# Tile-by-tile staging of x, other placements in the opening, and three turns in the sliding-window attention of a hybrid layer on eight cores

## The edit

x_stage is laid out tile by tile, so that each partition of a tile of x is one run of 4 KB and not eight of 512 B. The eight squares of the first piece are summed half on VectorE, half on TensorE, those of the second wholly on TensorE (DVE_SUMS); square_sums holds one piece at a time. The lows of the third piece go from VectorE to GpSimd, where those of the fourth were (LO_FIRST). The zeros of q16 are written at the start of GpSimd's program. The sliding-window scores of a row are 3 x 64 keys for each of two query blocks; they are now stored side by side, and the three 128-column pieces are turned (before, four, of 64 zeros each in two), the middle one holding both halos; the halo tile of the values is stored twice, each with zeros in the rows of the other. OPENING, ORDER, LOADS, POOL_LO and POOL_HI are new.

```diff
+DVE_SUMS = [KT // 2, 0] + [KT] * 9
-LO_FIRST = 3
+LO_FIRST = 2
-L_A, L_B = NFOX, NFOX + 2 * P + 1
+L_A, L_B = NFOX, NFOX + 1 + 3 * DH
 OPENING (its first steps)
-    ("sq", 0, 0), ("sum", 0, 0), ("ss", 0), ("root", 0), ("split", ("v", 0)), ("part_lo", ("v", 0)), ("norm", 0),
-    ("split", ("v", 1)), ("hi", 0), ("part_lo", ("v", 1)), ("lo", 0), ("sq", 1, 0), ("sum", 1, 0),
-    ("split", ("v", 2)), ("part_lo", ("v", 2)), ("split", ("v", 3)), ("part_lo", ("v", 3)), ("ss", 1),
-    ("job_hi", ("v", 0, 0)), ("root", 1), ("norm", 1), ("job", ("v", 0, 0)), ("split", ("k", 0)),
-    ("part_lo", ("k", 0)), ("evac", ("v", 0, 0)), ("hi", 1), ("lo", 1), ("split", ("k", 1)), ("part_lo", ("k", 1)),
-    ("job", ("v", 0, 1)), ("sq", 2, 0), ("take", ("v", 0, 0)), ("sq", 3, 0), ("sum", 2, 0), ("take", ("v", 0, 1)),
-    ("sum", 3, 0), ("job", ("v", 1, 0)), ("evac", ("v", 0, 1)), ("evac", ("v", 1, 0)), ("split", ("k", 2)),
-    ("prepare",), ("part_lo", ("k", 2)), ("split", ("k", 3)), ("part_lo", ("k", 3)), ("ss", 2), ("root", 2),
+    ("hi", 0), ("split", ("v", 1)), ("part_lo", ("v", 1)), ("lo", 0), ("sq", 1, 0), ("split", ("v", 2)),
+    ("part_lo", ("v", 2)), ("split", ("v", 3)), ("part_lo", ("v", 3)), ("ss", 1), ("job_hi", ("v", 0, 0)),
+    ("root", 1), ("norm", 1), ("job", ("v", 0, 0)), ("split", ("k", 0)), ("hi", 1), ("lo", 1), ("part_lo", ("k", 0)),
+    ("sq", 2, 0), ("evac", ("v", 0, 0)), ("split", ("k", 1)), ("split", ("k", 2)), ("part_lo", ("k", 1)),
+    ("job", ("v", 0, 1)), ("sq", 3, 0), ("sum", 2, 0), ("take", ("v", 0, 0)), ("take", ("v", 0, 1)), ("sum", 3, 0),
+    ("job", ("v", 1, 0)), ("evac", ("v", 0, 1)), ("root", 2), ("prepare",), ("part_lo", ("k", 2)),
+    ("split", ("k", 3)), ("ss", 2), ("evac", ("v", 1, 0)), ("evac", ("k", 0, 0)), ("norm", 2), ("take", ("v", 1, 0)),
...
 LOADS = [
-    ("x", 0), ("w", 0), ("w", 3), ("data",), ("w", 1), ("x", 1), ("w", 2), ("x", 2), ("w", 4), ("w", 5), ("w", 6),
-    ("x", 3), ("w", 7), ("x", 4), ("shapes",), ("w", 8), ("w", 10), ("w", 9),
+    ("x", 0), ("w", 0), ("data",), ("w", 2), ("w", 1), ("x", 1), ("w", 3), ("x", 2), ("w", 4), ("w", 6), ("w", 5),
+    ("x", 3), ("shapes",), ("w", 7), ("w", 10), ("x", 4), ("w", 9), ("w", 8),
 ]
 POOL_LO = [
-    ("gate", 0, 1), ("gate", 1, 0), ("gate", 1, 2), ("k", 1), ("k", 2), ("k", 3), ("q", 0, 0), ("q", 1, 0),
-    ("q", 1, 3), ("v", 0), ("v", 1), ("v", 3), ("va",),
+    ("gate", 0, 0), ("gate", 1, 0), ("gate", 1, 2), ("k", 1), ("k", 2), ("k", 3), ("ka",), ("q", 0, 0), ("q", 0, 2),
+    ("q", 1, 0), ("q", 1, 3), ("v", 0), ("v", 3),
 ]
 POOL_HI = [
-    ("gate", 0, 1), ("k", 1), ("k", 2),
+    ("gate", 0, 1), ("k", 2), ("ka",), ("q", 1, 0), ("q", 1, 1), ("va",),
 ]
...
-    xs = place("x_stage", [P, 2, KT, PW], F32)
+    xs = place("x_stage", [P, 2, 2, KT, P], F32)
...
+        L_SINK = (L_A, L_B + 3 * DH)
+        L_KEYS = (slice(L_A + 1, L_B), slice(L_B, L_B + 3 * DH))
+        L_TURN = (L_A + 1, L_A + 1 + P, L_A + 1 + 2 * P)
-        SWA_UNITS = ((0, 0), (0, 2), (1, 2), (1, 1))
+        SWA_UNITS = ((0, 0, 0), (0, 2, 1), (1, 3, 1), (1, 1, 2))
...
-                    sp.dma_start(xs[:, x_buffer(p), :, x_columns(p)], x_tiles[PIECES[p][0]]).then_inc(x_first[p], 16)
+                    sp.dma_start(xs[:, x_buffer(p), x_at(p)], x_tiles[PIECES[p][0]]).then_inc(x_first[p], 16)
...
             pool.memset(eps[:, :], EPS).then_inc(prepared, 1)
+            pool.wait_ge(prepared, 2)
+            for odd, _rows, other in halves():
+                chain(pool.memset(q16[other, 0, 1, odd * H // 2:(odd + 1) * H // 2, :], 0.0))
+                chain(pool.memset(q16[other, 1, 1, :, :].rearrange("p (i b) n -> p i b n", b=2)[:, :, odd, :], 0.0))
             pool.wait_ge(consts_loaded, 16)
...
                 if st[0] == "prepare":
-                    wait(pool, h_lo, done[0])
-                    wait(pool, w_lo_pool, done[1])
-                    wait(pool, w_hi_pool, done[3])
-                    wait_split(pool, ("v", 3))
-                    for odd, _rows, other in halves():
-                        chain(pool.memset(q16[other, 0, 1, odd * H // 2:(odd + 1) * H // 2, :], 0.0))
-                        chain(pool.memset(q16[other, 1, 1, :, :].rearrange("p (i b) n -> p i b n", b=2)[:, :, odd, :], 0.0))
                     pool.wait_ge(shapes_loaded, 48)
...
-                    n = P * len(GROUPS[g]) if g < SWA else 4 * P
+                    n = P * len(GROUPS[g]) if g < SWA else 3 * P
...
                 if st[0] == "sum":
                     _, p, i = st
                     dve.wait_ge(squared, tiles_before(p) + i + 1)
-                    if p >= 2 and i == 0:
-                        dve.wait_ge(summed, p - 1 if p < FIRST else p)
+                    if p and i == 0:
+                        dve.wait_ge(summed, p)
...
                 if st[0] == "ss":
                     p = st[1]
-                    pe.wait_ge(sq_summed, tiles_before(p + 1))
                     if p >= 2:
                         pe.wait_ge(normed_h, KT * (p - 1))
-                    pe.matmul(factor_bank(p)[:, 0:piece_width(p)], ones[:, :], ssq[:, x_columns(p)], start=True, stop=True
-                              ).then_inc(summed, 1)
+                    w, by_dve = piece_width(p), DVE_SUMS[p]
+                    if by_dve < KT:
+                        pe.wait_ge(squared, tiles_before(p + 1))
+                    for i in range(len(PIECES[p])):
+                        for k in range(by_dve, KT):
+                            ins = pe.matmul(factor_bank(p)[:, i * P:(i + 1) * P].rearrange("p (a n) -> p a n", a=2), ones[:, :],
+                                            squares_of(p, i)[:, :, k, :], start=k == by_dve, stop=k == KT - 1 and not by_dve)
+                    if by_dve:
+                        pe.wait_ge(sq_summed, sum(len(PIECES[q]) for q in range(p + 1) if DVE_SUMS[q]))
+                        ins = pe.matmul(factor_bank(p)[:, 0:w], ones[:, :], ssq[:, 0:w], start=by_dve == KT, stop=True)
+                    ins.then_inc(summed, 1)
```

More of the change, by code:

```diff
@@ L94 @@
 V_ONE, V_LO, V_W = DH, DH + 2, 2 * DH + 2
-L_A, L_B = NFOX, NFOX + 2 * P + 1
-L_W = NFOX + 2 * (2 * P + 1)
+L_A, L_B = NFOX, NFOX + 1 + 3 * DH
+L_W = NFOX + 2 * (3 * DH + 1)
 BC = {}
@@ L140 @@
 ORDER = [
[L141 to L150, removed]
+    ("evac", 2, 1), ("pt", 2, 1), ("exp", 2, 3), ("pt", 2, 2), ("pt_lo", 2, 0), ("bias", 1, 3), ("gated", 2, 1),
+    ("evac", 2, 2), ("exp", 2, 4), ("pt", 2, 3), ("exp", 2, 5), ("pt", 2, 4), ("split", 2, 1), ("pt_lo", 2, 1),
+    ("PV", 2, 0), ("T", 2, 2), ("S", 1, 4), ("S", 1, 5), ("job", 2, 2), ("T", 2, 3), ("bias", 1, 4), ("bias", 1, 5),
+    ("pt_lo", 2, 2), ("max", 1, 0), ("gated", 2, 2), ("part_lo", 2, 1), ("evac", 2, 3), ("exp", 1, 0),
+    ("split", 2, 2), ("S", 0, 0), ("job", 2, 3), ("job", 1, 0), ("T", 2, 4), ("PV", 2, 1), ("part_lo", 2, 2),
+    ("pt_lo", 2, 3), ("y_sum", 3, 0), ("exp", 1, 1), ("split", 2, 3), ("part_lo", 2, 3), ("pt_lo", 2, 4),
+    ("bias", 0, 0), ("gated", 2, 3), ("pt", 2, 5), ("split", 1, 0), ("exp", 1, 2), ("evac", 1, 0), ("pt", 1, 0),
+    ("PV", 2, 2), ("YT", 4, 0), ("S", 0, 1), ("T", 2, 5), ("PV", 2, 3), ("PV", 2, 4), ("T", 1, 0), ("y", 4, 0),
+    ("S", 0, 2), ("y_hi", 4, 0), ("bias", 0, 1), ("pt_lo", 2, 5), ("part_lo", 1, 0), ("gated", 1, 0), ("S", 0, 3),
+    ("job", 1, 1), ("bias", 0, 2), ("y_lo", 4, 0), ("T", 1, 1), ("PV", 2, 5),
 ]
@@ L164 @@
-    ("lo", 2), ("job", ("k", 0, 1)), ("evac", ("k", 0, 1)), ("take", ("v", 1, 1)), ("lo", 3), ("hi", 3),
-    ("sum", 4, 0), ("sq", 4, 1), ("sum", 4, 1), ("take", ("k", 0, 1)), ("job", ("k", 0, 2)), ("evac", ("k", 0, 2)),
-    ("take", ("k", 0, 2)), ("split", ("q", 1, 0)), ("part_lo", ("q", 1, 0)), ("root", 4), ("job", ("k", 0, 3)),
[3 rows of a table removed]
-    ("split", ("q", 1, 2)), ("sq", 5, 0), ("evac", ("v", 2, 1)), ("sum", 5, 0), ("sum", 5, 1), ("take", ("v", 2, 1)),
[3 rows of a table removed]
-    ("split", ("q", 1, 3)), ("part_lo", ("q", 1, 3)), ("norm", 5), ("job", ("v", 4, 1)), ("job", ("v", 5, 0)),
@@ L175 @@
[L175 to L179, removed]
[11 rows of a table removed]
@@ L191 @@
[L191 to L195, removed]
@@ L196 @@
-    ("twice", ("q", 0, 1)), ("split", ("ka",)), ("evac", ("q", 0, 1)), ("take", ("q", 0, 1)), ("sum", 9, 0),
[4 rows of a table removed]
[L201 to L204, removed]
@@ L205 @@
-    ("twice", ("q", 0, 3)), ("lo", 9), ("job", ("v", 13, 1)), ("evac", ("v", 13, 1)), ("take", ("q", 0, 3)),
-    ("ss", 10), ("root", 10), ("job", ("k", 3, 0)), ("norm", 10), ("take", ("v", 13, 1)), ("take", ("k", 3, 0)),
-    ("job", ("k", 3, 1)), ("evac", ("k", 3, 0)), ("hi", 10), ("split", ("gate", 1, 0)), ("lo", 10),
-    ("evac", ("k", 3, 1)), ("evac", ("k", 3, 2)), ("evac", ("v", 15, 0)), ("evac", ("v", 14, 0)),
-    ("take", ("k", 3, 1)), ("take", ("k", 3, 2)), ("part_lo", ("gate", 1, 0)), ("job", ("k", 3, 2)),
[6 rows of a table removed]
@@ L216 @@
```

(95 more changed lines are left out.)

27 lines of the change are left out of this document (9 added, 18 removed), and 62 rows, old and new, of the table OPENING.

## The program it belongs to

```python
def hybrid_layer(x, w_in, b_in, sinks, rel_bias, w_br_a, w_br_b, w_out, g_pre, g_post):   # x (1, 2048, 1024) f32
    h = rms_norm(x, g_pre)
    z = jnp.einsum('bsd,dp->bsp', h, w_in) + b_in
    qa, ka, va, ga, qf, kf, vf, gf, fz, ma, mb = split_columns(z)
    ya = swa_sink_attention(qa, ka, va, sinks, rel_bias)      # 8 heads, 2 kv heads, dh 64; own and previous chunk of 64
    ya = ya * jax.nn.silu(ga)
    log_f = jax.nn.log_sigmoid(fz)
    yb = forgetting_attention(qf, kf, vf, log_f)              # 8 heads, causal over all 2048 rows, + c_t - c_s
    yb = yb * jax.nn.silu(gf)
    merged = (jax.nn.sigmoid(ma) * jnp.einsum('bsw,wd->bsd', ya, w_br_a)
              + jax.nn.sigmoid(mb) * jnp.einsum('bsw,wd->bsd', yb, w_br_b))
    out = jnp.einsum('bsd,de->bse', merged, w_out)
    return x + rms_norm(out, g_post)
```

## Where the time went without the edit

| | before |
|---|---|
| median of 3 runs | 410.15 us (408.25 to 459.35) |
| profiled execution, its own time | 408.73 us |
| its span in the trace, slowest core | 407.0 us (cores 405.1 to 407.0) |
| granted TensorE clock | 0.993 to 0.999 of full speed |
| TensorE (PE) busy | 368.2 us, 90% |
| VectorE (DVE) busy | 293.9 us, 72% |
| ScalarE (ACT) busy | 204.1 us, 50% |
| GpSimd (POOL) busy | 116.1 us, 29% |
| chain that ended last | PE 75%, DVE 10%, DMA 6%, issue 3% |

### Its profile

How to read it: one execution, slowest core, us unless ns; L and a number is a source line. 1 busy time by engine, 2 the same in 40 slices (tenths; PEclk the granted TensorE clock), 3 DMA queues, 4 the chain that set the end, 5 groups by cost and what they waited for, 6 DMA issues and landing times.

```text
span 407.0 us, 8479 instructions; the slowest of 8 cores (405.1 to 407.0 us)
## 1 busy us (share of the span) xinstructions
PE 368.2 (90%) x3307; PEld 285.6 (70%) x3307; DVE 293.9 (72%) x649; ACT 204.1 (50%) x370; POOL 116.1 (29%) x112
## 2 busy tenths in 40 slices
PE   0089697999999999999999998999999999899994
PEld 0068576746688558885686886898888988786661
DVE  1799968865679366675317487989989897777775
ACT  3544517363644336344315464566757767454633
POOL 0793924370400403315400365222122122000000
PEclk9999999999999999999999999999999999999999
DMA  6947261731051321110101648976566647858102
GB/s 177 317 138 194 93 171 43 217 99 57 2 157 52 88 69 53 53 52 2 52 2 27 145 125 229 227 200 166 178 192 159 168 139 245 279 164 245 60 2 103
DMA packets 31281, 52.28 MB, mean 128 GB/s; under 512 B 1770, under 2 KB 20874, under 8 KB 31242
## 3 DMA queue, kind: packets, MB, share of 16 engines
q1 hardware_dynamic: 31242, 51.74, 44.0%
HBM read 50.45 MB, written 1.28 MB: 127 GB/s over the span
## 4 chain that ended last, share of the span: by engine, by line
PE 75%; DVE 10%; DMA 6%; issue 3%; POOL 2%; ACT 2%; SPq 1%; DVEq 0%; POOLq 0%
PE bank L1458 36%; PE bank L1451 16%; PE bank L1431 5%; PE bank L1543 4%; PE bank L1558 4%; PE bank L1494 3%; DMA w_stage<-w_v 3%; DMA c_row<-forget_c 2%; DMA rel<-rel 1%; DVE h_own L1235 1%; DVE square_sums L1211 1%; DVE x_stage L1227 1%; POOL wk L939 1%; PE bank L1522 1%; PE bank L1523 1%
## 5 line engine op out<-in xcount | busy, mean ns | idle before, releaser
L1458 PE MATMUL bank<-h_own,w_ring 128*128 128x256 f16 (+1 forms) x792 | 92.9, 274 | 0.0
L1458 PEld LDWEIGHTS bank<-h_own,w_ring 128*128 128x128 f16 x792 | 76.7, 98 | 10.7
L1451 PE MATMUL bank<-wv,h_chunks 128*128 128x260 f16 x672 | 76.9, 274 | 1.3 <-issue 1.3
L1458 PE MATMUL bank<-h_chunks,wk 128*128 128x512 f16 (+1 forms) x384 | 74.2, 352 | 0.0
L1451 PEld LDWEIGHTS bank<-wv,h_chunks 128*128 128x128 f16 x672 | 65.7, 98 | 11.4 <-issue 1.6
L1458 PEld LDWEIGHTS bank<-h_chunks,wk 128*128 128x128 f16 x384 | 37.6, 98 | 33.6
L1216 DVE SCALAR_TENSOR_TENSOR w_ring<-w_stage,w_ring 128x1024 f16<-128x1024 f32 x35 | 45.8, 1307 | 11.4 <-ACT w_ring L1058 11.2
L929 POOL TENSOR_SCALAR w_ring<-w_stage 128x1024 f16<-128x1024 f32 x20 | 21.9, 1096 | 80.4 <-PE bank L1458 80.4
L1156 DVE SCALAR_TENSOR_TENSOR keys<-bank,bias,keys 64x512 f16<-64x512 f32 (+1 forms) x40 | 25.7, 643 | 25.6 <-ACT keys L992 25.0
L992 ACT ACTIVATE keys<-bank,bias 64x512 f16<-64x512 f32 (+1 forms) x40 | 23.8, 596 | 32.9 <-PE bank L1458 32.6
L1105 ACT ACTIVATE probs_t<-bank 128x512 f16<-128x512 f32 (+1 forms) x48 | 25.9, 541 | 25.2 <-PE bank L1543 25.1
(11 more groups left out here) (161 smaller groups left out, 621.1 us busy)
## 6 DMA issues: line engine op xcount, KB each, us to landing
w_stage<-w_p SPq DMA_DIRECT2D x42, 512.0 KB, 4.6
x_stage<-x_tiles SPq DMA_DIRECT2D x17, 512.0 KB, 6.5
c_row<-forget_c SPq DMA_DIRECT2D x8, 576.0 KB, 5.3
w_out_stage<-w_p SPq DMA_DIRECT2D x8, 512.0 KB, 5.8
c_row<-forget_c SPq DMA_DIRECT2D x8, 448.0 KB, 5.9
w_stage_keys<-w_p SPq DMA_DIRECT2D x4, 512.0 KB, 10.3
w_stage<-w_v SPq DMA_DIRECT2D x3, 520.0 KB, 10.6
x_own<-x_own SPq DMA_DIRECT2D x1, 1024.0 KB, 11.2
```

The lines of the kernel that those rows point to most:

```text
L1451: ins = pe.matmul(dst[:, 0:2 * VP], h_of(c, a)[:, k, t * P:(t + 1) * P], wv16[:, b, k, 2 * g * VP:2 * (g + 1) * VP], **flags)
L1458: ins = pe.matmul(dst[:, 0:n_cols], w[a][:, k, :], h_of(c, b)[:, k, 0:n_cols], **flags)
```

## Timing with the edit

New time over old: 1.029, so slower.

| | before | after |
|---|---|---|
| median | 409.88 us (4 runs) | 423.12 us (4 runs, 421.44 to 462.76) |
| ratio, with its 95% interval | | 1.029 [1.025, 1.033] |
| profiled execution, its own time | 408.73 us | 422.33 us |
| its span, slowest core | 407.0 us | 420.5 us |
| TensorE busy, slowest core | 368.2 us | 396.8 us |

What follows compares the result with a forecast made beforehand. The prediction took TensorE to bound the kernel. Gains of 1.5, 3 and 0.9 us summed to 5.4 us, less about 0.5 for added products and waits: 5 us, giving 404.5 us, between 400.5 and 409.

Steps and rivals of the forecast that it cites:

- TensorE bounds the kernel, and idle time in the opening is what can be won: Whole kernel: TensorE has work in all 45 us from 120 to 165 us; nearly all its idle time lies in the opening.
- Each product keeps its duration: All TensorE products: an assumption under every term, never written as one and given no size.
- about 0.5 us: TensorE: cost taken off the gain for the added products and for sums that now wait for the previous product.
- A first job earlier by 1 to 3 us, of which a low part moved to VectorE takes most back: 1.5 us together: Opening: second tile's sum leaves VectorE, second v panel's low part joins it; with longer x pieces, 1.5 us gained.
- 3 us for the k lows: Opening: GpSimd's wait for the shapes ends sooner, returning TensorE's 3.4 us wait before the k projections; 3 us counted.
- Nothing more out of the opening: Opening: no gain counted there beyond the 1.5 us around the first job and 3 us for the k projections.
- 0.9 us in the attention: Attention: three sliding-window turns per head instead of four, 0.11 us saved in each of eight heads.
- The strongest way to the other side: Opening and attention: new orders block an in-order engine, opening gains nothing, attention loses waits; 413 us, slower by over 2%: 0.06.

## Review

### Why the prediction was wrong

The main cause: in the kernel after, TensorE's granted clock falls from full speed to 0.81 of it at 27.5 to 28.5 us, and comes back after 161 us; in the profiled execution this met four cores, which took 418.2 to 420.5 us, while the others took 392.4 to 396.6 us. An execution in which two or more cores lose their clock in this way (a mean of about 0.93 or less) is called fallen. 12 of 12 executions of the kernel after had fallen, on two to eight cores, and 8 of 49 of the kernel before. The part of the change that brings it is the summing of the first two tiles' squares on TensorE: with these two sums put back on VectorE, and all else of the change kept, the kernel took 399.5 us, 0.976 [0.973, 0.980] of the time before, and none of 4 executions fell. With only the second tile's sum on TensorE it took 421.5 us and 8 of 8 fell, with only half of the first tile's 423.3 us and 6 of 8. With zero operands, the program of the kernel after took 397.5 us and none of 4 fell.

By point:

- *TensorE bounds the kernel, and idle time in the opening is what can be won.* Right, and it is the reason why the clock costs so much: on a fallen core TensorE is busy for the whole of every 30 us from 30 to 240 us, so a slower clock passes straight into the span, 24 us of it.
- *Each product keeps its duration.* The step that failed, not written as a term but under all of them: the sum took every row at the clock of the kernel before, 0.99 to 1.00. The products added for the first two tiles' sums were priced, together with the new waits of later sums, at "about 0.5 us"; they brought on 24 us. By themselves they do not cost but save 1 to 2 us.
- *A first job earlier by 1 to 3 us, of which a low part moved to VectorE takes most back: 1.5 us together.* The first job came 1.6 us sooner (19.3 instead of 21.0 us in the mean of eight cores), but hardly for the reason given: with both sums back on VectorE it still came at 19.6 us. The low part took nothing back. The forecast let it lengthen VectorE's work ahead of the first h lows; such an operation took 2.46 us before and 1.24 us after, and the first h lows 1.29 us instead of 3.62, with GpSimd idle beside them. What the products of the sums did was to shorten the first job behind them, to 3.6 us from 4.8 us with the sums on VectorE.
- *3 us for the k lows.* Right: TensorE's waits for them, 3.4 us on the slowest core, went to zero. GpSimd made its identity and mask at 27.9 us instead of 40.2 us (core 7), as the forecast's reason has it; new placements of other panels came with it and were not tried apart.
- *Nothing more out of the opening.* Too small: the first causal product of the attention came at 229.7 us instead of 239.5 us, in the mean of the undisturbed cores, 9.8 us sooner. From the first job to 60 us TensorE stood for 0.8 us instead of 5.4, where the forecast had only the 3.4 us; it left out a wait of 1.0 to 3.3 us for the h lows ahead of the second tile's job. It also left out the clock of the kernel before, which on four of the eight cores (1, 2, 4 and 6) was at 0.50, the 1.2 GHz level, for 3.4 us between 29 and 36 us, behind this wait; that is 1.7 us of full-speed work, and no core of the kernel after shows it.
- *0.9 us in the attention.* The attention and the end together gave 1.7 us in that mean. TensorE's busy time on its turns fell by 1.3 us on core 7 (160 records, 25.8 us, instead of 168, 27.1 us), so the term is near; what the new order gave was not told apart.
- *The strongest way to the other side was an in-order engine held up by the new orders, 413 us.* It did not happen: VectorE waits 0.94 us for TensorE ahead of the fourth tile's sum on core 4, and on core 7 TensorE's waits grew nowhere. The loss came from a place where the forecast had no rival.

Had the clock held, 397 to 400 us would also have been below the forecast range of 400.5 to 409 us, so the gain of the schedule was undersized too.

How far the cause goes. Shown: the fall hangs on the sums of squares on TensorE. On one chip, 22 of 24 executions of the three kernels with one or both of these sums on TensorE fell, and 2 of 7 of the kernel with both on VectorE and f16 products in the place of the second. It also depends on the operands (0 of 4 with zeros), and a 7 us pause of TensorE right ahead of it avoids it (0 of 8 executions, but 407.1 us, since the clock is then at its 1.2 GHz level for some 6 us). Refuted: that unbroken TensorE work alone does it; the old kernel with its pauses filled ran 9 of 10 times without the fall. Against the earlier first job as the cause: with half of the first tile's sum on TensorE that job started at 19.4 us and 6 of 8 fell, with no sum there it started at 19.6 us and none of 4 fell, on another chip. Open: whether the f32 products alone tip it, or only with busy transfers and engines at 24 to 28 us. For the first, f16 products begun in the same place left 5 of 7 executions alone, though the work behind them came 2.7 us later; against it as the whole story, the f32 products of the second tile put into the filled old kernel made only 5 of 12 fall, beside 3 of 17 of the unchanged old kernel, too few executions to tell the two apart. The kernels with zeros, with the pause and with both sums on VectorE ran on another chip, beside the kernel before (3 of 17 fallen) but not beside the kernel after, so their 0 of 4 and 0 of 8 lean on the kernel after falling on every chip; it was run again on one.

The Trainium skill (TensorE: Matmul & The Clock Gate, Seeing it yourself) tells of a peak-current limiter at 13/16 of the clock, 1.95 GHz, which zero operands do not trip. The level (0.81) and the zero operands agree with these traces. It also has the whole die slowed and the limit held while the load lasts; here in the profiled execution two of each die's four cores fell while the other two stayed at 0.997 or more, and the clock came back at 188 to 190 us with TensorE busy 4.00 of 4.00 us, so on these points the measurement decides.

### What to carry to other kernels

When a kernel on all cores is bound by TensorE, a change that fills the first idle time has to be judged with the granted clock of every core beside the busy time: the slower cores here were busier, 396.8 us against 369 us of TensorE time, with the same work. If spans of equal cores split in two groups, take the cores at full clock as the measure of the schedule, and take the parts of the change out one by one, the smallest included; the part that was worth 1 to 2 us cost 24. And count executions, not only a median: a rate of 12 of 12 or 2 of 7 is the result.
